# DRAM copies and casts moved between the stretches of a pass, an earlier last recurrence and 1 MB first loads in a hybrid decoder layer on eight cores

## The chip, the cores and the metric

The kernel runs as one program on the 8 NeuronCores of one Trainium2 chip. The metric is the device time of the slowest core in microseconds (us). Each core has TensorE (PE: matmuls), VectorE (DVE), ScalarE (ACT), GpSimd (POOL) and SyncE (SP). In this kernel SP and POOL issue all the DMAs. The program is the same on all cores; data tables say which tiles each core owns.

## The reference

One decoder layer on x of shape (2, 8192, 1024) in float32:

```python
x = x + 0.5 * rms_norm(swiglu(rms_norm(x, ffn1_pre_g), ffn1_w_gu, ffn1_w_down), ffn1_post_g)
y = hybrid_mixer(rms_norm(x, mix_pre_g), ...)       # RG-LRU channels || sliding-window attention, then w_o
x = x + rms_norm(y, mix_post_g)
x = x + 0.5 * rms_norm(swiglu(rms_norm(x, ffn2_pre_g), ffn2_w_gu, ffn2_w_down), ffn2_post_g)

def swiglu(x, w_gu, w_down):                        # d_ff = 2816
    gate, up = jnp.split(x @ w_gu, 2, axis=-1)
    return (silu(gate) * up) @ w_down

# hybrid_mixer: proj = h @ w_in; on 512 channels: conv (width 4), r, i = sigmoid(block_diag(..)),
# a = exp(8 * r * log_sigmoid(lam)), h_t = a_t * h_(t-1) + sqrt(1 - a_t^2) * i * xc, times gelu(gate_lru);
# on 8 heads of 64: attention over a window of 128 with sinks; both halves normed, then @ w_o
```

## The kernel before

**Tiles and passes.** The sequence of a batch row is cut into tiles of 512 tokens, held transposed as [128, 8, 512] (eight chunks m of 128 channels). A core works in passes, one tile through one FFN each. Pass 0 takes tiles 0 and 1 together through FFN 1 (every weight is used twice); the passes 2 to 17 take one tile each. A pass has a **gate stretch** of 22 gate units (`gu`: 8 matmuls for gate, 8 for up, L573 and L579) and a **down stretch** of 8 down units (`down`: 22 matmuls, L603, in two weight halves). Between these units a pass does the small steps of the mixer of earlier tiles. The last five passes (13 to 17) are the second FFN of the core's own tiles, with tile set A, B or 2 as weights (for A and B each core picks its own through a table).

**Steps.** For a tile t the *recurrence* is: `yend`/`yn` (norm of the FFN output), `yr` (VectorE, L980 and L983: scale and residual add, a pair for each m), `sq mx`, `fin mx`, `nr mx` (the norm that makes hnm), `hst` (hnm stored), then for four chunks c `lp` (projection, L559), `cv` (conv), `xb`, `lg` (gates, L634), `lm`, `ix`, `ls` (scan, L1073) and `hs` (h stored). The *attention* of an own tile i is `hg` (gather of hnm), `q`, `k`, `v`, `sc`, `ex`, `nm`, `tr`, `pv`; `hl` gathers h, `yc` multiplies it with the gelu gate `gp`; `ln` and `la` are the two norms. The *finish* is `op` (projection with w_o, L559), `fin o`, `or` (L1128 and L1132: scale and residual add), `zg` (gather of the residual). `sq f`, `fin f`, `nr f` are the pre-norm of the next FFN; `nr f` writes hnf (L1020), which the first gate unit of the next pass reads. A norm's sum goes over PE (L619), its Ln and Exp over ScalarE (L808, L811). For the last two own tiles (i = 3, 4) op, or and the pre-norm stand at the end of the passes 15 and 16, and the next pass's first gate unit needs them.

**What sets the order.** A table `PLACES` gives each step a place in units of the pass: 0 to 21 are the gate units, 22 to 29 the down units, 31 the next pass. `schedule` sorts all steps by place, and every engine's queue is made from that one list, in its order. Waits are semaphores on the exact step.

**Weights.** A ring of five slots in SBUF (`NSLOT`). Each use of a slot (a gate unit's 512 KB, a down unit's half of 352 KB, a projection's 256 KB) is asked for when the use five before it is done (`position`). In pass 0 GpSimd loads the float32 weights with a cast to bf16 (`cast_load`, L1174), and SP writes them back to DRAM; later passes load bf16 over SP (L1328), or over GpSimd where a core picks its set (L1187).

**Copies and casts in DRAM.** The other weights are cast from float32 to bf16 in DRAM (`chunk`, L1201: 56 casts from pass 2 on, six in a pass, at the slots of `cast_plan`). A cast waits for the gate matmuls of its unit, or the first half of its down unit. `xcopy` (L1287) copies the last three input tiles into z_save, from which `zg` gathers: three copies of 256 KB in each of the passes 2 to 9. An xcopy waits for nothing; it stands in GpSimd's queue where its place puts it, that is right behind the last cast ahead of it.

**Start.** SP issues sixteen tile loads of 256 KB (tiles 0 and 1), GpSimd the first cast load at once and the other four after `xld05`, the sixth of them.

Of the kernel before, what the change touches and what calls it, by code (L numbers as in the profile page):

```python
# [54 lines left out]
        [26.36, 26.38, 26.62], "sq f": [15.31, 20.71, 21.1, 21.31, 21.62, 21.87, 22.54, 23.06], "fin f": [25], "nr f":  # L55
        [29, 29.65, 29.78, 30.11]},
# [28 lines left out]
        25.25, 27.6], "ls": [20.85, 22.65, 25.65, 28.5], "hs": [25.4, 26.99, 27.23, 29.01], "yend": [.31], "yn":  # L85
        [.51], "q": [1.01, 1.01, 1.2, 1.31], "k": [2.11], "v": [1.01], "hl": [10.9], "sc": [3.9, 5.68, 6.84, 8.85,
# [9 lines left out]
        "yr": [.21, .37, .37, .37, .37, .37, .54, .7], "zst": [8.05, 8.85, 11.75, 12.95], "sq mx": [1.29, 1.8, 2.31,  # L96
# [3 lines left out]
        26.83], "ls": [20.65, 24.8, 26.35, 30.17], "hs": [23.7, 25.39, 28.25, 32.9], "yend": [.01], "yn": [-1.09],  # L100
        "q": [-1.42, .01, .9, 1.3], "k": [1.01], "v": [10.4], "hl": [1.61], "sc": [4.3, 5.62, 7.88, 9.33, 11.68,
# [12 lines left out]
        23.65, 27.97], "ls": [20.61, 22.59, 24, 28.18], "hs": [17.64, 20.34, 21.35, 22.23], "yend": [.81], "yn":  # L114
# [1420 lines left out]
```

## Time and profile before

| what | us |
|---|---|
| three runs | 2684.96, 2686.65, 3070.58 |
| median | 2686.65 |
| the profiled execution | 2684.93 |
| its spans, cores 0 to 7 | 2669.4, 2683.4, 2662.9, 2678.6, 2677.8, 2669.8, 2677.2, 2664.7 |
| mean granted clock of PE | 0.982 to 0.985 of full |
| busy on core 1, of 2683.4 | PE 2562.7, DVE 1544.6, ACT 1449.2, POOL 216.1 |

The profiled execution is told by its slowest core, core 1: the time is 1.5 us above that core's span. Every time in the views is counted from the span's start. An engine's "idle before" is the time without work ahead of an instruction, with what ended it. The profile's "issue to landing" is the time from a DMA instruction on its queue to its semaphore.

### The profile page before, as it was taken

Reading aid. Unit: us, or ns where it says so; the run is one execution under the profiler, and the core shown is the slowest. Engines: PE = TensorE matmul, PEld = TensorE weight load, DVE = VectorE, ACT = ScalarE, POOL = GpSimd, SP = SyncE. Lnnn points to the kernel's source line nnn. Section 1 sums busy time; section 2 is a strip of 40 time slices with the busy share of each in tenths; the row PEclk is TensorE's granted clock in tenths of the full one; section 3 lists DMA queues with packets and bytes.
Section 4 is the critical chain, followed back from the end, with each engine's and each line's share of the span. In section 5 each row is a group of like instructions: output and inputs, shape, how many; then the busy total and the mean of one; then the engine's idle time right before and its main releaser. Section 6 shows DMA issues by size and latency. Waiting matters only on the chain.

```text
span 2683.4 us, 41741 instructions; the slowest of 8 cores (2662.9 to 2683.4 us)
## 1 busy us (share of the span) xinstructions
PE 2562.7 (96%) x12120; PEld 1152.6 (43%) x12120; DVE 1544.6 (58%) x2468; ACT 1449.2 (54%) x2425; POOL 216.1 (8%) x262
## 2 busy tenths in 40 slices
PE   6999999999999999999999999999999999799797
PEld 2444444444444444444444444444444344244343
DVE  3330776465646465655555766766855666477352
ACT  3122585546463637373646585776764657457421
POOL 1110000000000000000000000012222212000000
PEclk9999999999999999999999999999999999899898
DMA  9976567676868676767877665556466665356344
GB/s 203 171 148 140 146 157 194 175 190 169 203 165 212 166 215 165 213 184 228 204 220 201 200 189 187 177 163 192 159 195 198 191 189 182 110 186 195 98 151 132
DMA packets 178971, 480.50 MB, mean 179 GB/s; under 512 B 27904, under 2 KB 36224, under 8 KB 175808
## 3 DMA queue, kind: packets, MB, share of 16 engines
q1 hardware_dynamic: 136800, 356.67, 43.1%
q0 software_dynamic: 41952, 121.16, 21.8%
q8 instruction: 107, 1.75, 0.3%
q14 instruction: 112, 0.92, 0.1%
HBM read 454.72 MB, written 93.06 MB: 204 GB/s over the span
## 4 chain that ended last, share of the span: by engine, by line
PE 82%; DMA 6%; DVE 5%; issue 3%; ACT 3%; SPq 0%; DVEq 0%; ACTq 0%; POOL 0%; POOLq 0%
PE ps L573 23%; PE ps L579 23%; PE ps L603 22%; PE ps L559 8%; PE ps L619 2%; DMA s_ring<-bd 2%; PE ps L591 1%; DMA s_X<-xs 1%; DMA s_ring<-bwin 1%; PE ps L634 1%; PE ps L692 1%; DVE s_hnf L1020 1%; PE ps L682 1%; DVE s_y L980 0%; DVE s_ycat L1128 0%
## 5 line engine op out<-in xcount | busy, mean ns | idle before, releaser
L573 PE MATMUL ps<-s_hnf,s_ring 128*128 128x512 bf16 x3168 | 766.3, 384 | 19.8 <-DVE s_hnf L1020 10.7
L579 PE MATMUL ps<-s_hnf,s_ring 128*128 128x512 bf16 x3168 | 755.2, 382 | 0.0
L603 PE MATMUL ps<-s_act,s_ring 128*128 128x512 bf16 x2992 | 669.7, 380 | 8.3 <-DMA s_ring<-bd 7.3
L741 ACT ACTIVATE s_sg<-ps 128x512 f32<-128x512 f32 x396 | 235.4, 595 | 513.2 <-PE ps L573 502.7
L966 DVE SCALAR_TENSOR_TENSOR s_sg<-s_sg,ps 128x512 f32<-128x512 f32 x396 | 271.2, 685 | 409.9 <-ACT s_sg L741 401.3
L573 PEld LDWEIGHTS ps<-s_hnf,s_ring 128*128 128x128 bf16 x3168 | 308.0, 98 | 406.4 <-issue 56.4
L579 PEld LDWEIGHTS ps<-s_hnf,s_ring 128*128 128x128 bf16 x3168 | 311.9, 98 | 378.9 <-issue 10.5
L603 PEld LDWEIGHTS ps<-s_act,s_ring 128*128 128x128 bf16 x2992 | 291.5, 98 | 364.1 <-issue 20.3
L972 DVE TENSOR_TENSOR s_act<-ps,s_sg 128x512 bf16<-128x512 f32 x374 | 258.8, 692 | 74.9 <-PE ps L579 49.3
L559 PE MATMUL ps<-s_hnm,s_ring 128*128 128x512 bf16 x832 | 194.9, 380 | 8.9 <-DVE s_hnm L1020 4.9
L795 ACT ACTIVATE s_sqn<-s_X 128x512 bf16<-128x512 f32 x256 | 156.4, 625 | 78.7 <-DVE s_X L983 49.8
L1020 DVE SCALAR_TENSOR_TENSOR s_hnf<-s_X,s_vec,s_rs_n 128x512 bf16<-128x512 f32 x136 | 93.2, 746 | 148.0 <-ACT s_rs_n L811 147.7
L750 ACT ACTIVATE s_y<-ps 128x512 f32<-128x512 f32 x136 | 80.2, 590 | 179.2 <-PE ps L603 179.2
L980 DVE SCALAR_TENSOR_TENSOR s_y<-s_y,s_gh,s_rs_y 128x512 f32<-128x512 f32 x136 | 101.4, 745 | 73.1 <-ACT s_rs_y L774 73.1
L559 PEld LDWEIGHTS ps<-s_hnm,s_ring 128*128 128x128 bf16 x832 | 80.8, 98 | 109.0 <-issue 13.8
L619 PE MATMUL ps<-s_sqn,s_ones 128*128 128x512 bf16 x328 | 87.6, 395 | 37.7 <-ACT s_sqn L795 29.4
L817 ACT ACTIVATE s_xl<-ps 128x512 f32<-128x512 f32 x64 | 38.1, 596 | 155.8 <-DVE s_xl L1027 117.3
L741 ACT ACT_TABLE_LOAD x72 | 92.4, 1283 | 32.3 <-PE ps L573 31.3
L1035 DVE SCALAR_TENSOR_TENSOR s_xc<-s_xl,s_vec,s_xc 128x512 f32<-128x512 f32 x128 | 96.1, 751 | 12.0 <-DVE s_xc L1035 0.5
L983 DVE TENSOR_TENSOR s_X<-s_X,s_y 128x512 f32<-128x512 f32 x128 | 88.6, 692 | 14.0 <-DVE s_y L980 0.9
L1020 DVE SCALAR_TENSOR_TENSOR s_hnm<-s_X,s_vec,s_rs_n 128x512 bf16<-128x512 f32 x120 | 83.5, 745 | 16.9 <-PE ps L559 10.2
L1187 POOL DMA_INDIRECT s_ring<-bgu,s_table x66 | 66.2, 1003 | 289.9 <-PE ps L579 135.2
(163 smaller groups left out, 2198.1 us busy)
## 6 DMA issues: line engine op xcount, KB each, us to landing
s_ring<-bgu SPq DMA_DIRECT2D x286, 512.0 KB
s_ring<-bd SPq DMA_DIRECT2D x208, 352.0 KB
s_ring<-bwin SPq DMA_DIRECT2D x114, 256.0 KB
s_X<-xs SPq DMA_DIRECT2D x96, 256.0 KB, 4.4
z_save<-s_X SPq DMA_DIRECT2D x32, 512.0 KB, 6.0
s_ring<-wgu POOLq DMA_DIRECT2D x22, 512.0 KB
bgu<-s_ring SPq DMA_DIRECT2D x22, 512.0 KB, 8.4
bgu<-wgu POOLq DMA_DIRECT2D x22, 512.0 KB, 9.1
```

The costliest lines, as they stand in the source:

```text
L559: ins = pe.matmul(bank[:, 0:rhs.shape[2]], lhsT=slot(key)[:, kk * 128:(kk + 1) * 128], rhs=rhs[:, kk, :], start=(kk == 0), stop=(kk == 7))
L573: ins = pe.matmul(bg[:], lhsT=w[:, kk * 256:kk * 256 + 128], rhs=hnf[s % 2][:, kk, :], start=(kk == 0), stop=(kk == 7))
L579: ins = pe.matmul(bu[:], lhsT=w[:, kk * 256 + 128:kk * 256 + 256], rhs=hnf[s % 2][:, kk, :], start=(kk == 0), stop=(kk == 7))
L603: ins = pe.matmul(bank[:], lhsT=w[:, kk % HJ * 128:(kk % HJ + 1) * 128], rhs=act_of(s, kk), start=(kk == 0), stop=(kk == NJ - 1))
L619: ins = pe.matmul(bank[:], lhsT=ones[:], rhs=sqn[kk][:], start=(kk == 0), stop=(kk == n - 1))
L741: ac.activation(out=sg[n % 2][:], in_=ps[2 * (n % 2)][:], func=AF.Tanh, scale=0.5).then_inc(*S["sig"](s, j))
L795: ac.activation(out=sqn[m][:], in_=src, func=AF.Square).then_inc(*S["osq"](kind, t, m))
L966: ve.scalar_tensor_tensor(out=sg[n][:], in0=sg[n][:], scalar=1.0, in1=ps[2 * n][:], op0=ALU.add, op1=ALU.mult).then_inc(*S["gmul"](s, j))
L972: ve.tensor_tensor(out=act_of(s, j), in0=ps[2 * n + 1][:], in1=sg[n][:], op=ALU.mult).then_inc(*S["act"](s, j))
L980: ve.scalar_tensor_tensor(out=ym, in0=ym, scalar=gh[:, g + m:g + m + 1], in1=rs[:], op0=ALU.mult, op1=ALU.mult).then_inc(*S["ya"](s, m))
L1020: ve.scalar_tensor_tensor(out=dst, in0=src, scalar=vec[:, col + kk:col + kk + 1], in1=rs_of(kind)[:], op0=ALU.mult, op1=ALU.mult).then_inc ...
L1035: ve.scalar_tensor_tensor(out=x_c[:], in0=xl[:, c, kk:kk + NT], scalar=cw(c, kk), in1=x_c[:], op0=ALU.mult, op1=ALU.add).then_inc(*S["cv"] ...
```

## The change

Three edits of the code and one of the table:

1. `xcopy` in the passes 2 to 9 moves from the places 26.36, 26.38, 26.62 (pass 2) and 8.94, 22.68, 23.07 (3 to 9) to 2.2, 6.2, 13.2. The slots of the casts are 0, 4, 8, 16, 23, 27 instead of 0, 4, 8, 21, 25, 29: the cast of place 21 (the last gate unit) moves to 16, those of down units 3 and 7 to 1 and 5.
2. The tiles 0 and 1 come in two loads of 1 MB each (four chunks m, 8 KB per partition) instead of eight of 256 KB; the first cast load now waits for the first of them and the other four for the second.
3. The recurrence of tile 15 begins in pass 15: its `yend`, `yn` and first `yr` have places below 0 in pass 16, that is before the end of pass 15, and all its steps stand three to five units earlier. In pass 15 all of `op` 3 and `fin o` stand ahead of down unit 7.
4. The other places of the passes 12 to 16 are new numbers too, most of them within one unit of the old.

```diff
     2: {
...
-        [26.36, 26.38, 26.62], "sq f": [15.31, 20.71, 21.1, 21.31, 21.62, 21.87, 22.54, 23.06], "fin f": [25], "nr f":
+        [2.2, 6.2, 13.2], "sq f": [15.31, 20.71, 21.1, 21.31, 21.62, 21.87, 22.54, 23.06], "fin f": [25], "nr f": [29,
...
     16: {
-        "yr": [.11, .21, .41, .9, 1.5, 1.5, 2.3, 2.5], "zst": [2.41, 8.28, 18.6, 21.35], "sq mx": [.4, .45, 1.57,
+        "yr": [-1.44, -1.14, -1.04, -0.44, -0.04, .16, .36, .76], "zst": [-0.64, 6.27, 6.92, 26.66], "sq mx": [.02,
...
-    slots = (0, 4, 8, 21, 25, 29)
+    slots = (0, 4, 8, 16, 23, 27)
     for n, chunk in enumerate(chunks):
         plan.setdefault((2 + n // 6, slots[n % 6]), []).append(chunk)
...
-                        ac.wait_ge(*S["xld%d%d" % (t % 2, m)][t])
+                        ac.wait_ge(*S["xld%d%d" % (t % 2, m if t > 1 else m // 4 * 4)][t])
...
+            po.wait_ge(*S["xld00"][0,])
             cast_load(0)
-            po.wait_ge(*S["xld05"][0,])
+            po.wait_ge(*S["xld04"][0,])
             for u in range(1, NSLOT):
                 cast_load(u)
...
+            def xload_half(t, m):
+                sp.dma_start(out=X[t][:, m:m + 4, :].rearrange("p a b -> p (a b)"),
+                             in_=xs[t][:, NT * m:NT * (m + 4)]).then_inc(*S["xld%d%d" % (t, m)](t))
...
-            for p in order[:8]:
-                xload(*p[1:])
-            for m in range(8):
-                xload(1, m)
+            for t in range(2):
+                for m in (0, 4):
+                    xload_half(t, m)
```

**GpSimd, pass 5 and the head of pass 6.** `bgu<-wgu` is a cast, `z_save<-xs` a copy. Before, the casts of slots 0, 4 and 8, a copy, the cast of slot 21, two copies, then the casts of slots 25 and 29 and pass 6's first three:

```order
L1201 DMA bgu<-wgu 256x1024 x3
L1287 DMA z_save<-xs 128x512
L1201 DMA bgu<-wgu 256x1024
L1287 DMA z_save<-xs 128x512 x2
L1201 DMA bgu<-wgu 256x1024 x5
L1287 DMA z_save<-xs 128x512
```

After, a copy stands behind each of the casts of slots 0, 4 and 8; the last row is the casts of slots 16, 23 and 27 and pass 6's slot 0:

```order
L1200 DMA bgu<-wgu 256x1024
L1286 DMA z_save<-xs 128x512
L1200 DMA bgu<-wgu 256x1024
L1286 DMA z_save<-xs 128x512
L1200 DMA bgu<-wgu 256x1024
L1286 DMA z_save<-xs 128x512
L1200 DMA bgu<-wgu 256x1024 x4
```

The pair of copies behind the last gate unit's cast is gone; each copy has a cast of the gate stretch ahead of it.

**TensorE, end of pass 15**, from the first `op` row (L559) to the first gate unit of pass 16 (L573). L603 is the last down unit, L591 the sum of squares for the FFN's post-norm, L619 `fin o` and `fin f`. Before:

```order
L559 MATMUL ps<-s_hnm,s_ring 128x512 x40
L603 MATMUL ps<-s_act,s_ring 128x512 x22
L591 MATMUL ps<-s_sqy,s_ones 128x512
L559 MATMUL ps<-s_hnm,s_ring 128x512 x24
L619 MATMUL ps<-s_sqn,s_ones 128x512 x16
L573 MATMUL ps<-s_hnf,s_ring 128x512 x8
```

After (line numbers one less):

```order
L558 MATMUL ps<-s_hnm,s_ring 128x512 x64
L618 MATMUL ps<-s_sqn,s_ones 128x512 x8
L602 MATMUL ps<-s_act,s_ring 128x512 x22
L590 MATMUL ps<-s_sqy,s_ones 128x512 x2
L618 MATMUL ps<-s_sqn,s_ones 128x512 x8
L572 MATMUL ps<-s_hnf,s_ring 128x512 x8
```

All eight projections (64 matmuls) and `fin o` moved ahead of the down unit, and `yend` (the second L591) ahead of `fin f`.

**VectorE, end of pass 15 into pass 16**, from the last `or` add (L1132) on. L980 and L983 are the `yr` pairs of tile 15, L1020 is `nr f` for tile 16, L966 and L972 the products of gate unit 16.0. Before:

```order
L1132 TENSOR_TENSOR s_X<-s_X,s_ycat 128x512
L1020 SCALAR_TENSOR_TENSOR s_hnf<-s_X,s_vec,s_rs_n 128x512 x8
L966 SCALAR_TENSOR_TENSOR s_sg<-s_sg,ps 128x512
L972 TENSOR_TENSOR s_act<-ps,s_sg 128x512
L980 SCALAR_TENSOR_TENSOR s_y<-s_y,s_gh,s_rs_y 128x512
L983 TENSOR_TENSOR s_X<-s_X,s_y 128x512
L980 SCALAR_TENSOR_TENSOR s_y<-s_y,s_gh,s_rs_y 128x512
```

After:

```order
L1131 TENSOR_TENSOR s_X<-s_X,s_ycat 128x512
L979 SCALAR_TENSOR_TENSOR s_y<-s_y,s_gh,s_rs_y 128x512
L982 TENSOR_TENSOR s_X<-s_X,s_y 128x512
L979 SCALAR_TENSOR_TENSOR s_y<-s_y,s_gh,s_rs_y 128x512
L982 TENSOR_TENSOR s_X<-s_X,s_y 128x512
L979 SCALAR_TENSOR_TENSOR s_y<-s_y,s_gh,s_rs_y 128x512
L982 TENSOR_TENSOR s_X<-s_X,s_y 128x512
L1019 SCALAR_TENSOR_TENSOR s_hnf<-s_X,s_vec,s_rs_n 128x512 x8
L979 SCALAR_TENSOR_TENSOR s_y<-s_y,s_gh,s_rs_y 128x512
```

Three `yr` pairs moved ahead of the eight rows of `nr f`.

## Rows read from the trace of the kernel before

**Rows 1.** the page: TensorE's busy time, share of the span, instructions

```profile
PE 2562.7 (96%) x12120; PEld 1152.6 (43%) x12120; DVE 1544.6 (58%) x2468; ACT 1449.2 (54%) x2425; POOL 216.1 (8%) x262
```

**Rows 2.** windows of core 1 by stretch (start:end, length, busy by engine, clock)

```profile
760.40:805.60 45.20, 42.26 (x196) 18.99 (x196) 21.41 (x35) 30.35 (x46) 1.11 (x2) 1.00 0.67 173
1406.00:1450.60 44.60, 42.37 (x196) 18.89 (x196) 21.33 (x35) 30.13 (x46) 3.59 (x5) 1.00 0.78 197
2245.20:2328.70 83.50, 68.58 (x335) 29.66 (x332) 32.01 (x52) 48.49 (x96) 15.19 (x14) 0.92 0.40 126
2328.70:2459.50 130.80, 122.40 (x597) 54.17 (x598) 99.04 (x165) 80.83 (x152) 1.89 (x2) 0.93 0.53 158
2459.50:2544.30 84.80, 68.18 (x311) 29.18 (x309) 27.57 (x45) 42.02 (x81) 1.88 (x2) 0.88 0.51 160
```

**Rows 3.** timeline, start of the run (start, us, engine, line, operation)

```profile
18.02 1.27 ACT L795 ACTIVATE s_sqn<-s_X 128x512 bf16<-128x512 f32 x2 [1.21 <-DMA s_X<-xs]
...
22.53 5.22 PE L573 MATMUL ps<-s_hnf,s_ring 128*128 128x512 bf16 x8 [2.51 <-DVE s_hnf L1020]
```

**Rows 4.** waits of TensorE over the whole run (total, times, longest)

```profile
PE ps L603 <- DMA s_ring<-bd: 7.3, 6, 2.9
```

**Rows 5.** waits of TensorE from 2328.7 to 2544 us (pass 16)

```profile
PE ps L573 <- DVE s_sg L966: 2.7, 1, 2.7
PE ps L591 <- ACT s_sqy L758: 2.5, 1, 2.5
PE ps L559 <- DVE s_hnm L1020: 2.1, 1, 2.1
```

**Rows 6.** timeline of GpSimd from 750 to 810 us (pass 5)

```profile
756.87 0.55 POOL L1201 DMA_DIRECT2D bgu<-wgu  x1 [51.16 <-PE ps L573]
757.42 1.20 POOL L1287 DMA_DIRECT2D z_save<-xs  x2
781.28 0.55 POOL L1201 DMA_DIRECT2D bgu<-wgu  x1 [22.66 <-PE ps L603]
```

**Rows 7.** issue to landing of the two z_save copies of 757 us

```profile
DMA to landing us min/median/max: 11.0/11.6/12.2
```

**Rows 8.** the chain of work from 755 to 775 us

```profile
758.21 12.32 DMA s_ring<-bd
```

**Rows 9.** timeline of TensorE, first gate units of pass 5

```profile
678.05 1.89 PE L573 MATMUL ps<-s_hnf,s_ring 128*128 128x512 bf16 x8
...
691.86 1.89 PE L573 MATMUL ps<-s_hnf,s_ring 128*128 128x512 bf16 x8
```

**Rows 10.** issue to landing of the cast issued at 676.8 us

```profile
DMA to landing us min/median/max: 13.0/13.0/13.0
```

**Rows 11.** the page, DMA issues: casts of 1 MB to 512 KB

```profile
bgu<-wgu POOLq DMA_DIRECT2D x22, 512.0 KB, 9.1
```

**Rows 12.** windows of core 1 within the start

```profile
6.00:12.00 6.00, 1.75 (x3) 0.31 (x3) 0.39 (x3) 1.89 (x3) 0.00 (x0) 1.00 0.97 179
12.00:14.00 2.00, 0.00 (x0) 0.00 (x0) 0.00 (x0) 0.37 (x1) 0.00 (x0) 1.00 1.05 321
```

**Rows 13.** issue to landing of 1 MB to and from hn_save

```profile
DMA to landing us min/median/max: 7.3/8.4/9.4
```

**Rows 14.** timeline, end of pass 15

```profile
2298.42 4.91 PE L603 MATMUL ps<-s_act,s_ring 128*128 128x512 bf16 x22 [0.97 <-DMA s_ring<-bd,s_table]
...
2312.25 0.75 DVE L1128 SCALAR_TENSOR_TENSOR s_ycat<-s_ycat,s_vec,s_rs_o 128x512 f32<-128x512 f32 x1 [23.85 <-ACT s_rs_o L811]
2313.11 0.69 DVE L1132 TENSOR_TENSOR s_X<-s_X,s_ycat 128x512 f32<-128x512 f32 x1
...
2327.82 5.39 DVE L1020 SCALAR_TENSOR_TENSOR s_hnf<-s_X,s_vec,s_rs_n 128x512 bf16<-128x512 f32 x8 [3.81 <-ACT s_rs_n L811]
```

**Rows 15.** the chain of work from 2440 to 2482 us (pass 16)

```profile
2452.25 7.55 DMA h_save<-s_hseq
...
2460.67 10.01 DMA s_ycat<-h_save,s_table
```

More of the change, by code:

```diff
@@ L54 @@
         [22.25, 23.82, 28.58, 30.91], "xload": [14.73, 15.12, 15.22, 15.22, 17.28, 18.18, 19.91, 21.39], "xcopy":
-        [26.36, 26.38, 26.62], "sq f": [15.31, 20.71, 21.1, 21.31, 21.62, 21.87, 22.54, 23.06], "fin f": [25], "nr f":
-        [29, 29.65, 29.78, 30.11]},
+        [2.2, 6.2, 13.2], "sq f": [15.31, 20.71, 21.1, 21.31, 21.62, 21.87, 22.54, 23.06], "fin f": [25], "nr f": [29,
+        29.65, 29.78, 30.11]},
     3: {
@@ L62 @@
         21.96, 25.97, 27.67], "ls": [21.05, 23.95, 27.05, 29.85], "hs": [22.4, 28.55, 30.9, 30.9], "yend": [.52],
-        "yn": [.41], "xload": [10.1, 10.82, 12.24, 12.24, 13.27, 14.29, 15.32, 16.94], "hg": [7.26], "xcopy": [8.94,
-        22.68, 23.07], "sq f": [15.6, 17.76, 18.92, 20.08, 21.24, 22.5, 23.56, 24.72], "fin f": [25.8], "nr f":
-        [24.94, 27.12, 27.86, 29.56]},
+        "yn": [.41], "xload": [10.1, 10.82, 12.24, 12.24, 13.27, 14.29, 15.32, 16.94], "hg": [7.26], "xcopy": [2.2,
+        6.2, 13.2], "sq f": [15.6, 17.76, 18.92, 20.08, 21.24, 22.5, 23.56, 24.72], "fin f": [25.8], "nr f": [24.94,
+        27.12, 27.86, 29.56]},
     11: {
@@ L80 @@
     12: {
[4 rows of a table removed]
-        25.25, 27.6], "ls": [20.85, 22.65, 25.65, 28.5], "hs": [25.4, 26.99, 27.23, 29.01], "yend": [.31], "yn":
-        [.51], "q": [1.01, 1.01, 1.2, 1.31], "k": [2.11], "v": [1.01], "hl": [10.9], "sc": [3.9, 5.68, 6.84, 8.85,
[9 rows of a table removed]
-        "yr": [.21, .37, .37, .37, .37, .37, .54, .7], "zst": [8.05, 8.85, 11.75, 12.95], "sq mx": [1.29, 1.8, 2.31,
[3 rows of a table removed]
-        26.83], "ls": [20.65, 24.8, 26.35, 30.17], "hs": [23.7, 25.39, 28.25, 32.9], "yend": [.01], "yn": [-1.09],
-        "q": [-1.42, .01, .9, 1.3], "k": [1.01], "v": [10.4], "hl": [1.61], "sc": [4.3, 5.62, 7.88, 9.33, 11.68,
[12 rows of a table removed]
-        23.65, 27.97], "ls": [20.61, 22.59, 24, 28.18], "hs": [17.64, 20.34, 21.35, 22.23], "yend": [.81], "yn":
[4 rows of a table removed]
-        "yr": [-0.89, -0.75, .01, .58, .71, .71, 2.16, 2.16], "zst": [-0.54, -0.49, 10.69, 16.78], "sq mx": [.3, .83,
[13 rows of a table removed]
-        "yr": [.11, .21, .41, .9, 1.5, 1.5, 2.3, 2.5], "zst": [2.41, 8.28, 18.6, 21.35], "sq mx": [.4, .45, 1.57,
[3 rows of a table removed]
-        "ls": [10.65, 12.35, 16.65, 20.46], "hs": [12.7, 16.19, 20.52, 20.7], "yend": [.02], "yn": [.11], "hg":
[9 rows of a table removed]
[4 rows of a table added]
+        25.35, 28.6], "ls": [20.85, 23.35, 25.75, 29.4], "hs": [26.99, 27.03, 28.9, 29.21], "yend": [.11], "yn":
+        [-1.69], "q": [-4.32, .21, 1.16, 1.16], "k": [-4.09], "v": [1.61], "hl": [13.2], "sc": [3.9, 5.68, 6.84, 8.85,
[8 rows of a table added]
+        "yr": [-1.53, .76, .76, .76, 2.14, 2.36, 3.58, 3.76], "zst": [2.25, 5.65, 9.75, 10.55], "sq mx": [1.19, 1.7,
[22 rows of a table added]
+        "yr": [-1.29, -1.15, -0.39, .18, .31, 1.76, 1.76, 1.81], "zst": [-8, -3.49, 12.48, 12.49], "sq mx": [.68, .73,
[13 rows of a table added]
+        "yr": [-1.44, -1.14, -1.04, -0.44, -0.04, .16, .36, .76], "zst": [-0.64, 6.27, 6.92, 26.66], "sq mx": [.02,
+        .4, .47, .97, 1.15, 1.15, 1.53, 1.63], "fin mx": [1.77], "nr mx": [1.09, 1.51, 1.92, 1.93], "hst": [1.81],
[12 rows of a table added]
     17: {
```

108 rows, old and new, of the table PLACES are left out of this document.

## The prediction

> **What bounds the kernel now.** Start with the page: TensorE (PE) is busy 2562.7 of 2683.4 us [rows 1], so an edit is worth only what it takes out of PE's 121 us of idle time, plus what it gives back of TensorE's half clock. I read the views in this order. First the windows by stretch, each cut at the first matmul of a stretch [rows 2]: in each row the stretch's length less "PE" is PE's idle time, and "PEclk" is the mean granted clock, where a mean of 0.92 means that 16% of the stretch ran at 1.2 GHz instead of 2.4. The reader should see three kinds of stretch. A down stretch of pass 5 takes 45.2 us with 2.9 idle, one of pass 10 takes 44.6 with 2.2 idle. Passes 15 and 16 are another thing: the last three rows, from 2245 to 2544 us, hold 14.9, 8.4 and 16.6 us of idle time at clocks of 0.92, 0.93 and 0.88. And there is the start, before the first gate matmul at 22.5 us [rows 3]. Then the waits of PE, to see who ends them: weights in the down stretches, in all 7.3 us in 6 waits [rows 4]; and in pass 16 VectorE and ScalarE [rows 5]. Last the chain of work and the timeline at those places.
>
> **Part 1: copies and casts leave the down stretch.** Per pass 2 to 9 the kernel issues six casts and three copies of 256 KB, all on GpSimd's queue. GpSimd waits only for a cast's gate, so the copies go out right behind the cast that stands ahead of them. In pass 5 a cast is issued at 756.87, and two copies at 757.42 [rows 6], just where the down stretch begins. The cast's neighbours pay: the copies land 11.0 and 12.2 us after issue [rows 7], and the weights for the second half of down unit 1, requested at 758.21, take 12.32 us [rows 8]. In the down stretch a half slot is asked for five half units ahead, some 12 us, so this is a stall of 2.9. After the change the two copies and this cast are gone from here, and single casts follow down units 1 and 5. Single casts stand behind down units 3 and 7 today (the first at 781.28 [rows 6]), and pass 5 shows no wait behind them: the 2.9 us of its stretch are all the one wait. So of the 7.3 us, all but pass 10's 2.2 [rows 2] should go: **-5.1 us** on this core.
>
> Where do they land? One copy now follows each of the casts at gate units 0, 4 and 8. What covers them is the lead of the ring: a gate unit's weights are asked for four units ahead, 678.05 to 691.86, so 13.8 us [rows 9]. The bound from the trace: the cast at 676.8 takes 13.0 us [rows 10], to 689.8, which leaves 2.1 us before unit 5 starts at 691.86. A copy behind it adds what two copies add to a cast's landing, halved. The later copy, whose issue is the second half of the 1.20 us from 757.42, lands 12.2 us after about 758.1, at 770.3; the cast ahead of them, with a cast's median of 9.1 [rows 11], at 756.9+9.1 = 766.0 [rows 6, 7]. That is 2.15 us for each copy. That would use the margin up and no more. Against that, the cast ahead of it in the queue moves from down unit 7 to unit 5, two units of 4.9 us earlier, where today it stands right ahead of the next pass's first. I take 0 us here; the bounds are 0 and the rival below.
>
> The Trainium skill (DMA: Bandwidth & Descriptors, Queues, rings and completion order) says that each DMA engine takes turns between the queues that have work, a packet at a time, so a transfer delays the weights beside it wherever it is put. The rows agree in that both kinds of stretch show the delay; by that rule alone nothing is gained but where the lead is longer, which is what the sum counts.
>
> Pass 10 is different. There the gather of the mixer's input (hg) stands ahead of the casts of slots 8 and 21 in GpSimd's queue and waits for the last gate unit, so both are issued together at the head of the down stretch, the 2.2 us. After the change slots 8 and 16 are held the same way, and the cast of slot 23 follows after one more down unit instead of three. Nearest row: 2.2 us for two. From 0 to +2.2; I take **+1**.
>
> **Part 2: the start.** Tile 0 comes in two loads of 1 MB instead of eight, and the first weight cast, which today is issued at once, waits for the first. Today the last two squares run from 18.02 at 0.63 us each, released by the last eighths' landing, and the first gate matmul starts at 22.53 [rows 3]. In 6 to 12 us, with that cast beside the tiles, the core moves 179 GB/s at full DMA share; in 12 to 14 us, without it, 321 [rows 12]. For a 1 MB transfer with 8 KB in a row per partition the nearest row is hn_save: 7.3 to 9.4 us [rows 13]. So the first half lands at 1.5+7.3 = 8.8 to 10.9, the second 3.3 us later at 321 GB/s: 12.1 to 14.2. Today the first gate matmul follows the last landing by about 4 us, with one square between; now four squares stand there, 1.9 us more, which makes 18 to 20. The other arm: the first weights are asked for at 8.8 to 10.9, and a cast takes 9.1 (median) to 13.0 us [rows 10, 11]: 18 to 24. The start is the later of the two: between 4.5 us earlier and 1.4 later. Later casts leave 2 to 4 us earlier too, so nothing behind is newly late. I take **-3**, near the fast end, since the first cast has few neighbours then.
>
> By the Trainium skill (DMA: Bandwidth & Descriptors, Bandwidth) a 1 MB load alone takes 6.15 us; with it the first half would be there at 7.7 and the start 4 to 5 us earlier.
>
> **Part 3: the end of pass 15.** Today PE does five op projections, then down 15.7, then three more, then the sum for the norm (fin o); the residual adds begin on VectorE at 2312.25, and the norm of tile 16 (hnf) at 2327.82, with PE almost idle between [rows 14]. After the change all eight projections and fin o stand ahead of down 15.7. fin o moves forward by down 15.7's 4.91 us, its wait of 0.97 and what little hides there: 5.9 us, and with it the chain of eight scale-and-add pairs, while down 15.7 now fills PE's gap. What is late next: three yr pairs of tile 15 stand on VectorE between the adds and hnf, at 0.75+0.69 us each (as the adds), some 4.4 us; VectorE sits idle 3.81 us there today [rows 14], so 0.6 is left over. Net 5.3 less 0.3 for evacuations in between: **-5** (bounds 0, if yr waits for its own norm, and -6).
>
> **Part 4: the last recurrence.** In pass 16 the chain runs from the last scan over the store of h (7.55 us) and its gather (10.01) to everything behind it on VectorE [rows 15], and PE waits 2.5 us at L591 for that. yr now starts before hnf 16 instead of behind gate unit 16.0, and every step of recurrence 15 is 3 to 5 units (3.45 us each and what is between) earlier, so the gather lands long before yc needs it: the 2.5 goes. So does the 2.1 at the first lp. The 2.7 at gate unit 16.3 (VectorE has four yr pairs ahead of the product) turns into a wait of PE for fin mx 15, now behind gate unit 1, with the last yr pair ahead of it: the same 3 us [rows 5]. GpSimd: hg 4 moves ahead of three op positions and waits for recurrence 15's norm; nobody behind it on GpSimd loads weights in pass 16, as those go over SP. SP: the store hst 15 is waited for five units earlier, and the weights behind it have the 13.8 us lead. Half clock: 7% and 12% below full in the two stretches (130.8 and 84.8 us [rows 2]) are about 19 us of lost matmul time at most; most hangs on the chain of adds at the end of the pass, which stays. I take 3 us back. Sum 2.5+2.1+3 = 7.6, **-8** rounded with small waits (bounds 0 and -12).
>
> The passes 12 to 14 have a new order too. I take 0; the bounds are one or two waits of the size of rows 5 either way, -3 to +4: SP's store of h from recurrence 11 now stands nearer to weights asked for behind it.
>
> **Sum.** -5.1 +1 -3 -5 -8 = -20.1 against the profiled execution's 2684.9 (span 2683.4): 2664.8. The median of before, 2686.65, lies 1.7 above that; I name **2666**. Own range of this case, from the bounds: 2652 to 2680.
>
> **The rivals.** (a) Waits change places: pass 16 is limited by VectorE, which has the same work in the same order between tighter neighbours, and the start hangs on the first cast. Then parts 2 and 4 give 0 to 2 and the rest stands: -5.1+1-5-1 = -10, **2677**. For it: VectorE is busy 99.04 of 130.8 us in the gate stretch of pass 16 [rows 2], and the 2.7 comes back in my own count. (b) The half clock gives more: without the waits of passes 15 and 16 ahead of the final chains, 8 us more, and the start its full 4.5: **2656** or below. (c) Slower: the gate stretches of passes 2 to 9 cannot hold the copies. It decides where cast and copy together take more than 13.8 us; the slowest row has 13.0 for the cast alone, and one copy adds 2.15, so a place that is as slow as that one stalls by 1.4 us. If all three places in all 8 passes did, 24x1.4 = 34 us: -15 (the other parts) +34 = **+19, 2706**. Against it: 9.1 is the median cast, and pass 5 has a copy behind the cast of slot 8 today with no wait in it. (d) It does not do what it says: the plan moves rows on the queues, but nothing that PE waits for; 2686.
>
> **How the numbers follow.** The forecast 0.58, (a) 0.22, (b) 0.10, (c) 0.05, (d) 0.05. The range reaches from (b) over (a) to 2684, which leaves out (c), (d) and the far end of (b): 2648 to 2684. About 2% (54 us) is what a measurement of this kernel can tell from no change. Faster by over 2% would need 2633: 0.02. Slower by over 2% would need 2740: 0.03. The same: 0.95.
>
> **What would show it.** In the changed kernel: no wait for s_ring<-bd in passes 2 to 9, and none for bgu at gate units 4 to 9 (rival c if there is); the first gate matmul at 19 to 20 us; in pass 15 the last down unit behind the projections and hnf 16 at about 2327.8 less 8 for what came before and 5 for itself; in pass 16 no wait behind the gather of h, and about 3 us at the sum for mx 15. I am wrong if the start or pass 16 keep their idle time, or if passes 12 to 14 grow by more than 4 us.

## The result and the profile after

Changed: 2666.14 us median of 6 runs (2663.05 to 2670.92); before, beside it on the same chip: 2684.59. The ratio is **0.9934, 95% interval 0.9920 to 0.9947**, so 17.7 us less. By 2% that is no difference; the interval lies clear of 1, so it is a real one, and the forecast of 2666 is met. It is met by a sum whose terms were partly wrong and cancel. Ratios, and medians over several runs, use here and below only the executions in which no die ran at a lower clock (the 3070.58 us from before is not among them). The profiled execution took 2666.96 us, its slowest core 2665.4. The rows below are core 1's (2664.6), as before; all lines from L559 on have numbers one lower than before.

The page's row on TensorE, which answers to [rows 1] (each page is of its run's slowest core, here core 2): busy 2554.5, 8.2 us less for the same 12120 matmuls, at a mean clock of 0.985 instead of 0.982, so that much goes with the clock, and the other 9.8 of the 18.0 us between the two slowest cores are idle time.

```profile
PE 2554.5 (96%) x12120; PEld 1151.6 (43%) x12120; DVE 1543.5 (58%) x2468; ACT 1443.4 (54%) x2421; POOL 213.6 (8%) x262
```

Windows of core 1, the same stretches as in [rows 2] and the gate stretch of pass 9 as the last (columns as there).

```profile
759.30:801.50 42.20, 42.20 (x197) 19.04 (x196) 21.50 (x35) 30.21 (x47) 1.10 (x2) 1.00 0.76 164
1408.80:1454.90 46.10, 42.31 (x195) 18.86 (x196) 21.27 (x35) 30.10 (x46) 3.59 (x5) 1.00 0.81 197
2242.90:2321.10 78.20, 68.42 (x336) 29.90 (x334) 36.66 (x59) 49.73 (x97) 13.83 (x14) 0.93 0.45 139
2321.10:2447.20 126.10, 119.17 (x592) 53.19 (x592) 97.44 (x164) 77.07 (x148) 2.83 (x3) 0.96 0.54 172
2447.20:2525.20 78.00, 64.56 (x313) 28.46 (x312) 24.98 (x40) 42.06 (x82) 0.94 (x1) 0.91 0.50 158
1190.10:1280.60 90.50, 87.68 (x398) 39.09 (x397) 52.75 (x83) 38.92 (x59) 4.40 (x7) 0.98 0.83 220
```

Pass 5's down stretch has lost its idle time (45.2 to 42.2), the three stretches of passes 15 and 16 are 5.3, 4.7 and 6.8 us shorter. Against that pass 10's down stretch is 1.5 us longer, and pass 9's gate stretch takes 90.5 us, where it took 86.0.

TensorE's waits over the whole run, those for weights in the down stretches ([rows 4]), for weights in the gate stretches, and the new one at the start:

```profile
PE ps L572 <- DMA s_ring<-wgu: 8.6, 1, 8.6
PE ps L572 <- DMA s_ring<-bgu: 6.8, 6, 2.7
PE ps L602 <- DMA s_ring<-bd: 3.8, 2, 2.1
```

The 7.3 us of waits for bd became 3.8, all in pass 10, and 6.8 us of waits for bgu are new. On this core the copies and casts brought nothing.

One core is little to read such small parts from. So I cut the trace of every core at the first matmul of each stretch and give the median core, with the range where it matters (of the six cores in each run whose trace has every matmul):

| stretch, us | before | changed |
|---|---|---|
| end of pass 0, from the span's start | 271.9 (269.4 to 272.6) | 268.9 (268.1 to 271.2) |
| passes 2 to 9, gate | 705.0 (704.4 to 705.1) | 707.4 (704.9 to 713.9) |
| passes 2 to 9, down | 339.2 (337.1 to 342.9) | 337.1 (337.1 to 338.9) |
| pass 10, down | 43.4 (42.1 to 45.8) | 46.4 (44.7 to 49.6) |
| passes 11 to 14 | 668.1 | 665.7 |
| pass 15, gate and down | 125.7 and 83.4 | 123.5 and 78.2 |
| pass 16, gate | 130.4 | 125.6 |
| pass 16, down | 79.2 (78.2 to 84.8) | 78.0 (78.0 to 78.7) |

### The profile page after: what moved, and what is told of

It is laid out like the page before. It is cut to its first block, busy times and chain, and to the rows that moved or that the text cites. A ratio compares the mean times of both kernels' runs of the same rounds, so it can differ in the third digit from the quotient of the medians.

```text
span 2665.4 us, 41726 instructions; the slowest of 8 cores (2650.5 to 2665.4 us)
## 1 busy us (share of the span) xinstructions
PE 2554.5 (96%) x12120; PEld 1151.6 (43%) x12120; DVE 1543.5 (58%) x2468; ACT 1443.4 (54%) x2421; POOL 213.6 (8%) x262
## 4 chain that ended last, share of the span: by engine, by line
PE 86%; DMA 5%; DVE 4%; ACT 3%; issue 2%; DVEq 0%; ACTq 0%; SPq 0%; POOLq 0%; POOL 0%
PE ps L602 25%; PE ps L572 23%; PE ps L578 23%; PE ps L558 8%; PE ps L618 2%; DMA s_ring<-bgu 2%; PE ps L590 1%; PE ps L633 1%; PE ps L681 1%; DMA s_ring<-bgu,s_table 1%; DVE s_y L979 1%; PE ps L691 1%; DVE s_X L982 1%; DVE s_hnf L1019 1%; DMA s_ring<-bd 1%
## 5 line engine op out<-in xcount | busy, mean ns | idle before, releaser
L965 DVE SCALAR_TENSOR_TENSOR s_sg<-s_sg,ps 128x512 f32<-128x512 f32 x396 | 271.2, 685 | 413.5 <-ACT s_sg L740 412.9
L1034 DVE SCALAR_TENSOR_TENSOR s_xc<-s_xl,s_vec,s_xc 128x512 f32<-128x512 f32 x128 | 96.1, 750 | 12.1 <-DVE s_xc L1034 0.5
L1072 DVE TENSOR_TENSOR_SCAN s_hseq<-s_a_t,s_hsin,s_i_t 128x512 f32<-128x512 f32 x64 | 82.2, 1284 | 16.3 <-DMA h_save<-s_hseq 7.5
## 6 DMA issues: line engine op xcount, KB each, us to landing
bgu<-wgu POOLq DMA_DIRECT2D x22, 512.0 KB, 11.2
```

Of the source, the lines that this page charges most:

```text
L965: ve.scalar_tensor_tensor(out=sg[n][:], in0=sg[n][:], scalar=1.0, in1=ps[2 * n][:], op0=ALU.add, op1=ALU.mult).then_inc(*S["gmul"](s, j))
```

## The experiments

All ratios are to the kernel before on the same chip, with their 95% intervals; the undivided change has 0.9934 [0.9920, 0.9947].

### Each part alone

e1_copies, the kernel before with this:

```
-    slots = (0, 4, 8, 21, 25, 29)
+    slots = (0, 4, 8, 16, 23, 27)
 2: -"xcopy": [26.36, 26.38, 26.62]    +"xcopy": [2.2, 6.2, 13.2]
 3: -"xcopy": [8.94, 22.68, 23.07]     +"xcopy": [2.2, 6.2, 13.2]
```

> The kernel before, with only the copies and casts of passes 2 to 10 moved (the six slots after gate units 0, 4, 8 and down units 0, 7, 11 of the half-unit count, and the copies at gate units 0, 4 and 8). Theory A (my forecast): the waits for bd in the down stretches of passes 2 to 9 go and nothing comes in their place: 5 us less on a core that had them, 1 us more in pass 10, ratio 0.998 to 0.999. Theory B (from the trace of the changed kernel): the copy behind a cast shows as waits of 0.7 to 2.8 us for bgu in the gate stretches of passes 5 to 9, 1 to 9 us a core, and pass 10 grows by 2 to 7 us, so on the slowest core the part gives nothing: ratio 0.999 to 1.002, the time within 2 us of before.

The slots are written wrongly in that text: they are gate units 0, 4, 8 and 16 and down units 1 and 5. Measured: **1.0007 [0.9982, 1.0032]**. Passes 2 to 9 take 1043.0 us in the median core (before 1044.3), but pass 10's down stretch 49.3 (before 43.4). The ratio's interval reaches from 5 us less to 9 us more; the median core's whole span, over all runs, is 2676.8 against 2669.5: 7 us longer, of which pass 10 is 6. Theory B, and a little worse than it: the part costs more than it brings.

e2_start has only the 1 MB loads and the two waits of the first casts:

> The kernel before, with only the start changed (tiles 0 and 1 in 1 MB loads, the first weight cast waiting for the first of them, the others for the second). Theory A (forecast): the first gate matmul comes 3 us earlier, at 19 to 20 us, 3 us less in all. Theory B (from the trace of the changed kernel): the first cast lands 12 to 15 us after it is issued, since the other casts and the second half travel beside it, so the first gate matmul comes 1 to 2 us later than before (22.6 to 24.9), and what is gained, 1 to 3 us by the end of pass 0, comes from the steps behind it. Theory C: nothing is gained by the end of pass 0; the 3 us seen there come from chance between executions.

Measured: 0.9992 [0.9982, 1.0002]. First gate matmul at 22.9 us in the median core (before 21.6), end of pass 0 at 269.5. But the kernels e1, e3, e4 and e11, whose start is the old one, end pass 0 at 269.6, 268.9, 269.7 and 270.7. So the 3 us of the first table (271.9 to 268.9) are mostly chance. With all kernels that share a start, the new one (268.9 in the median of five) is 0.8 us ahead of the old (269.7): nearer to theory C than to the others.

e3_last has only the order of passes 15 and 16 (tables 15 and 16 of the diff), e11_pass15 only that of pass 15. Table 16 alone was not run, so what pass 16 gives is e3 less e11.

> The kernel before, with only the order of passes 15 and 16 of the changed kernel. Theory A (forecast): 5 us less in the down stretch of pass 15, 8 less in pass 16, in all -13, about 2672. Theory B (from the two traces): -5.2 in the down stretch of pass 15, -2 in its gate stretch, -5 in the gate stretch of pass 16, -1 to -7 in its down stretch, in all -13 to -19. Theory C (rival a): the waits of pass 16 change places and only the 5 us of pass 15 are left: 2680.

> The kernel before, with only the order of pass 15 of the changed kernel (pass 16 keeps its own, and the last recurrence begins where it did). Theory A (forecast): the end of pass 15 gives 5 us in its down stretch (83.4 to 78.2) and pass 16 keeps its 130.4 and 79 to 84 us: 2678. Theory B: pass 15 gives the 5.2 and 2 more in its gate stretch, and pass 16's gate stretch gives some of its 5 us here already, since it starts with what pass 15 left: 2674 to 2677.

Measured: e3 **0.9936 [0.9921, 0.9950]**, as much as the whole change; e11 0.9970 [0.9958, 0.9981]. In e11 pass 15 gives all it has (down stretch 77.3), and pass 16 nothing: 130.7. Windows of core 1, pass 15 down and pass 16 gate, first of e11:

```profile
2240.10:2317.50 77.40, 68.36 (x335) 29.77 (x332) 32.75 (x52) 48.47 (x95) 13.82 (x14) 0.93 0.42 137
2317.40:2448.30 130.90, 122.50 (x597) 54.11 (x598) 99.06 (x165) 80.86 (x152) 2.83 (x3) 0.93 0.51 160
```

and the same two of e3:

```profile
2242.30:2320.50 78.20, 68.15 (x337) 29.81 (x334) 36.66 (x59) 49.70 (x97) 13.86 (x14) 0.95 0.43 139
2320.50:2445.40 124.90, 118.54 (x593) 53.11 (x593) 97.46 (x164) 77.28 (x148) 2.83 (x3) 0.96 0.54 174
```

By the ratios, about 8 us are pass 15's and 9 us the earlier recurrence's, within some 3 and 5 us. By the stretches of the median core the recurrence gives less: 6.2 us in pass 16's gate stretch (130.7 to 124.5) and 0.2 in its down stretch. Of the 6.0 us in the gate stretch of pass 16 on core 1 (130.9 to 124.9) idle time gives 2.0 by these rows (8.4 to 6.4), and 4.0 is PE's busy time (122.50 to 118.54) for nearly the same number of matmuls, at a clock of 0.96 instead of 0.93.

The trace shows where that clock went. In the kernel before (core 1), the gate stretch of pass 16 has three pieces at half clock behind its first matmuls, about 10 us in all (first three rows, columns as in [rows 2]). TensorE's waits there end at 2346.39 (2.7 us, at s_sg), 2365.58 (2.1, at the first lp) and 2436.44 (1.4); each piece begins within such a wait or at most 1.6 us behind it. In e3 (last row), with the 2.7 and the 1.4 gone and none above 2.1, the clock is full from 2329.4 to the end of the stretch:

```profile
2345.90:2349.20 3.30, 2.81 (x7) 1.02 (x8) 3.06 (x5) 1.60 (x3) 0.00 (x0) 0.50 0.80 326
2366.40:2369.70 3.30, 3.30 (x9) 1.22 (x8) 1.64 (x4) 0.60 (x1) 0.00 (x0) 0.50 0.99 369
2438.10:2441.40 3.30, 3.30 (x9) 1.22 (x8) 2.99 (x6) 1.85 (x4) 0.00 (x0) 0.50 0.64 256
2329.40:2445.40 116.00, 110.19 (x577) 50.76 (x575) 89.60 (x152) 73.75 (x143) 2.83 (x3) 1.00 0.57 183
```

It is no fixed price: the same wait of 2.0 us at the first lp has such a piece behind it on core 1 of the changed kernel and none on core 1 of e3.

e4_mid has only the order of passes 12 to 14:

> The kernel before, with only the order of passes 12 to 14 of the changed kernel. Theory A (forecast): no change, within -3 to +4 us. Theory B (from the two traces): passes 11 to 14 take 2 to 3.5 us less, most of it in pass 12, and the gate stretch of pass 15 is 1 to 3 us shorter, since it begins with less left over: -3 to -5 in all.

Measured: **0.9975 [0.9966, 0.9985]**, 6.7 us, where I had forecast nothing, and more than theory B's 3 to 5. Passes 11 to 14 take 664.2 us in the median core (before 668.1; pass 11 grows by 3.9, pass 12 shrinks by 5.4 and pass 13 by 2.0), and pass 15's down stretch 82.4 (83.4). In pass 12 of the kernel before TensorE waits for this in the gate stretch (core 1):

```profile
PE ps L559 <- DMA s_ring<-bwin: 1.8, 1, 1.8
PE ps L634 <- issue: 1.5, 1, 1.5
PE ps L692 <- DVE s_pr L1117: 1.5, 1, 1.5
```

and of the changed kernel only for this:

```profile
PE ps L691 <- DVE s_pr L1116: 1.4, 1, 1.4
```

### What the copies and casts cost, and where

e5_nocopies: the changed kernel, with e1's edit undone.

> The changed kernel, with the copies and casts of passes 2 to 10 put back to where they stood before. Theory A (forecast): the copies gave 4 us, so this is 4 us slower than the changed kernel, 2670. Theory B (from the run with the copies moved alone, which gave nothing): what they gave in the down stretches they took back in the gate stretches of passes 5 to 9 (up to 7 us on a core) and in pass 10 (3 to 7 us); without them the kernel is 2 to 8 us faster than the changed one: 2658 to 2664, pass 10's down stretch back at 42 to 46 us and up to 5 us of waits for bd in passes 2 to 9 again.

Measured: 0.9923 [0.9898, 0.9949]. That interval takes in the changed kernel's 0.9934; the median core's span, over all runs, is 2650.5 against 2658.2 for the changed kernel, on another chip. Theory B again, 7 to 8 us, from the other side; pass 10 gives half of it (42.7 against 46.4).

e6_hg changes one number, the place of the gather in the table of passes 3 to 10:

```
-"hg": [7.26]
+"hg": [21.5]
```

> The changed kernel, with one number changed: the gather of the mixer's input (hg) stands on GpSimd's queue behind gate unit 21 of pass 10 instead of behind unit 7, so that the casts of slots 8 and 16 are no longer held behind it. Theory B: the growth of pass 10 (down stretch 46.4 us in the median core against 43.4 before) is the two casts that are released together with the gather; the down stretch falls to 42 to 44 us and nothing else moves: 3 us less, 2663. Rival: it is the gather of 1 MB itself, and the cast of slot 23 behind it, that delay the weights, so the 46 us stay.

Measured: **0.9906 [0.9890, 0.9922]**, pass 10's down stretch 42.1 us in every core: 4.3 less in the median core, where 3 were expected. By the ratio it is 7 to 8 us; the stretches show no other part that changed by more than 1.2. GpSimd in pass 10 of the changed kernel (core 1), and TensorE there:

```profile
1407.24 1.02 POOL L1247 DMA_INDIRECT s_hnf<-hn_save,s_table  x1 [67.41 <-PE ps L578]
1408.53 1.00 POOL L1249 DMA_INDIRECT s_hnp<-tail_save,s_table  x1 [0.27 <-issue]
1409.52 1.50 POOL L1200 DMA_DIRECT2D bd<-wd  x2
1416.68 0.68 POOL L1200 DMA_DIRECT2D bd<-wd  x1 [5.65 <-PE ps L602]
...
1422.68 2.53 PE L602 MATMUL ps<-s_act,s_ring 128*128 128x512 bf16 x11 [1.68 <-DMA s_ring<-bd]
1429.91 2.53 PE L602 MATMUL ps<-s_act,s_ring 128*128 128x512 bf16 x11 [2.10 <-DMA s_ring<-bd]
```

GpSimd waits 67 us for the last gate unit, then lets out two casts at once, and the third 7 us later. The same place in e6: the casts of slots 8 and 16 went out in time, one cast follows.

```profile
1372.73 0.68 POOL L1200 DMA_DIRECT2D bd<-wd  x1 [30.53 <-PE ps L572]
1395.82 1.02 POOL L1247 DMA_INDIRECT s_hnf<-hn_save,s_table  x1 [22.41 <-PE ps L578]
1397.11 0.99 POOL L1249 DMA_INDIRECT s_hnp<-tail_save,s_table  x1 [0.27 <-issue]
1405.28 0.74 POOL L1200 DMA_DIRECT2D bd<-wd  x1 [7.18 <-PE ps L602]
```

The gather and the cast behind it are still there, so the rival is out: it was the held casts. (This also removes what the kernel before lost there, 1.3 us in the median core.)

e7_hgslots: e6 with the old six slots. e10_slot12: e9 (below) with the cast of slot 16 at unit 12. Both ask where the new waits of the gate stretches come from.

> As the last one (gather behind gate unit 21), and the casts in the old six slots (gate units 0, 4, 8 and 21, down units 3 and 7) with the copies in their new places. Theory B1: the waits at gate unit 19 of passes 5 to 8 (0.5 to 1.6 us each) come from the cast after gate unit 16, where the weights of the last recurrence's projections take part of the ring; they are gone here, and what is left are waits at gate unit 9 where SP is late. Theory B2: they come from the copies, and stay. For the down stretch: the single cast after gate unit 21 has no copies behind it, so no wait for bd comes back (42.1 us in each pass); if the cast alone does it, about 2.9 us per core come back. In all 2 to 5 us less than the changed kernel by B1.

> As the last one, and the cast of slot 16 moved to gate unit 12. Theory B1 (the cast after gate unit 16 stalls gate unit 19, because there the ring is shared with the weights of the recurrence's projections and the lead is 11.5 us instead of 13.8): the waits at gate unit 19 go. The cast then stands 4 units behind that of slot 8 and its copy: if these are through by then, no wait comes; the weights of gate unit 13 have 2.9 to 3.9 us of slack in the changed kernel. Gain 0.5 to 1.5 us a core, too little for the median to show. Rival: four casts in a row, 13.8 us apart, with a copy behind three of them, fill the queues, and gate units 12 to 14 wait instead.

Measured: e7 0.9914 [0.9893, 0.9935], e10 0.9914 [0.9899, 0.9928]. The changed kernel waits at gate unit 19, on core 1 in passes 5, 6 and 7 (pass 6, TensorE, and the answer for the weights' request at 864.4, which goes out 1.4 us after the cast of slot 16):

```profile
875.91 1.89 PE L572 MATMUL ps<-s_hnf,s_ring 128*128 128x512 bf16 x8 [1.33 <-DMA s_ring<-bgu]
...
DMA to landing us min/median/max: 11.3/11.3/11.3
```

A landing of 11 to 12 us was known from before [rows 7, 8]. The lead was not: at unit 19 it is 10.2 us (864.4 to the end of unit 18 at 874.6) and not 13.8, since the lp weights share the ring there.

The wait at unit 9 of pass 9, the 2.7 us on core 1, has a short lead too, from another cause. Its weights are asked for at 1212.04 and land 12.0 us later, but unit 8 ends at 1221.5, a lead of 9.5. Ahead of that request SP's queue has a store of the tile (L1384) that waits for VectorE's residual adds: 11.4 us in three such waits around here (first row, SP's waits from 1198 to 1213 us). A landing of 12.0 us would have fitted into 13.8. The kernel before asks as late (1213.68, with unit 9 at 1223.00) and does not wait there: the short lead is old, and the copy's share in the landing is new.

```profile
SPq L1379 <- DVE s_X L982: 11.4, 3, 5.1
1211.57 0.32 SPq L1384 DMA_DIRECT2D z_save<-s_X  x1
1212.04 9.94 SPq L1328 DMA_DIRECT2D s_ring<-bgu  x5
DMA to landing us min/median/max: 12.0/12.0/12.0
```

In e7 no core waits at unit 19, and no wait for bd comes back in passes 2 to 9 (337.1 us in every core), so a cast without copies behind it does not stall a down stretch. But nothing is gained by it: unit 9 of pass 9 waits on five of the six cores, 0.6 to 2.2 us, two of them wait up to 0.7 us at units 5, 6 or 8 too, and the gate stretches take 707.1 us, where e6 has 706.2. In e10 the waits moved instead of going: they are now at units 16 to 18, up to 2.9 us each, and two cores need 714 and 716 us for the gate stretches. The rival is right for e10 in kind; it had named units 12 to 14.

e12_oldplaces is e9 with all copies and casts in their old places:

> The version with the gather behind gate unit 21 and the first cast at once, but with all copies and casts of passes 2 to 10 in the places of the kernel before. Theory A (forecast): the places are worth 5 us by themselves, so this is slower than the same version with the new places (ratio 0.9904) by 4 to 5 us: 0.992. Theory B (from the runs so far): passes 2 to 9 take 1044 us in the median core with either set of places (the down stretches give what the gate stretches take), and pass 10's down stretch is 42.1 us with either once the gather stands late; so the ratio is 0.9900 to 0.991 and the places are worth nothing, or 1 us.

Measured: **0.9902 [0.9885, 0.9919]**, against 0.9904 for e9 with the new places. Passes 2 to 9 take 1043.7 and 1042.1 us, pass 10 42.1 in both. Theory B: what the places are worth cannot be told from nothing. Over the kernels here the median core's passes 2 to 9 take 1043.1 to 1046.4 us with the seven that have the old places and 1042.1 to 1044.5 with the five that have the new: the middle ones are 1043.9 and 1043.0.

The Trainium skill (DMA: Bandwidth & Descriptors, Queues, rings and completion order) says that each DMA engine takes turns between the queues that have work, a packet at a time. The traces agree in that the delay shows at either place: in the median core the same copies and casts cost about 2 us in the down stretches (339.2, and 337.1 without them) or up to 2.4 in the gate stretches (705.0 to 707.4).

### The start

e8_cast0 and e9_both are the changed kernel and e6, each with the wait of the first cast left away:

```
-            po.wait_ge(*S["xld00"][0,])
             cast_load(0)
```

> The changed kernel, with the first weight cast issued at once, as before, instead of behind the first half of tile 0 (the tiles still in 1 MB loads). Theory B: in the changed kernel the first gate matmul (22.6 to 24.9 us) waits for this cast, which lands 14.7 us after its issue at 10.1, while the norm is ready at 18.6. Issued 8 us earlier it lands earlier but makes the tile later: the two halves together move at the 179 GB/s of before instead of over 300, so the norm is ready at about 20 to 21 and the first gate matmul comes at 20 to 22, 2 to 3 us earlier, and as much less by the end of pass 0. Rival: what bounds pass 0 is the arrival of all the casts and tiles together, so the end of pass 0 stays where it is (268 to 270 us).

> The changed kernel with both findings: the gather behind gate unit 21 of pass 10, and the first weight cast issued at once. If the two are independent (one is the down stretch of pass 10, one the start), their gains add: the first alone gave a ratio of 0.9906 and the second 0.9923 where the changed kernel has 0.9934, so 0.9934 less 0.0028 less 0.0011, 0.9895, about 2655. Rival: the slowest core is another one each time, and what pass 10 gives on one core is already most of what can be had: 0.9906, no better than the first alone.

Measured: e8 0.9923 [0.9908, 0.9937], e9 **0.9904 [0.9890, 0.9919]**, the fastest with e12. The end of pass 0 is at 266.3 and 266.5 us, 2.5 us before the changed kernel's. By the slowest core e9's gain over e6 (0.9906) is not measurable, and the sum of the two gains (0.9895) is not reached; in the median core it is 2 us (2648.5 against 2650.8). The start of the changed kernel, GpSimd, ScalarE and TensorE of core 1, and the landing of that cast:

```profile
9.65 2.19 ACT L794 ACTIVATE s_sqn<-s_X 128x512 bf16<-128x512 f32 x4 [3.60 <-DMA s_X<-xs]
10.13 0.74 POOL L1173 DMA_DIRECT2D s_ring<-wgu  x1 [7.83 <-DMA s_X<-xs]
13.39 2.19 ACT L794 ACTIVATE s_sqn<-s_X 128x512 bf16<-128x512 f32 x4 [1.55 <-DMA s_X<-xs]
17.91 5.39 DVE L1019 SCALAR_TENSOR_TENSOR s_hnf<-s_X,s_vec,s_rs_n 128x512 bf16<-128x512 f32 x8 [10.79 <-ACT s_rs_n L810]
24.94 3.57 PE L572 MATMUL ps<-s_hnf,s_ring 128*128 128x512 bf16 x8 [8.63 <-DMA s_ring<-wgu]
...
DMA to landing us min/median/max: 14.6/14.6/14.6
```

The halves land at 9.6 and 13.3, and VectorE's part of the norm begins at 17.9. Before, it began here:

```profile
21.63 2.74 DVE L1020 SCALAR_TENSOR_TENSOR s_hnf<-s_X,s_vec,s_rs_n 128x512 bf16<-128x512 f32 x4 [15.03 <-ACT s_rs_n L811]
```

That is 3.7 us earlier (3.0 in the median core, 20.7 to 17.7), and then TensorE waits for weights. In e8, with the cast issued at 2.3, the first gate matmul is at 21.3, and what it waits for is still the cast:

```profile
21.25 3.44 PE L572 MATMUL ps<-s_hnf,s_ring 128*128 128x512 bf16 x8 [4.08 <-DMA s_ring<-wgu]
```

## Why the sum was right and some of its steps wrong

**Copies, down stretch: -5.1.** Right on core 1 in kind and size: no wait for bd in passes 2 to 9. But core 1 was the slowest core of that execution in part because it had these waits (the other part is in pass 16); three of the six cores had none, and the median core gives 2.1.

**Copies, gate stretch: 0.** This failed, and with it a sign that I had named: there should have been no wait for bgu at gate units 4 to 9, and there is one at unit 9. The landings were no longer than I had bounded (11.3 and 12.0 us against 15.15 for cast and copy). What was wrong is the lead: I took 13.8 us for every unit, and it is 10.2 at unit 19, where lp weights share the ring, and 9.5 at unit 9 of pass 9, where SP's store stands ahead of the request. Both are in the trace of the kernel before. It is rival (c) at a small scale: +2.4 us in the median core of this execution, up to +9 on one, instead of 34, since 0 to 6 places a core stall and not 24. In the four other kernels with the same places (e1, e6, e8, e9) it is 0 to 1.2 in the median core. (Rival (c)'s own sum is off too. It counts a place as 1.4 us late by starting the 15.15 us at the weights' request, where Part 1 starts them at the cast and comes out even; and its "-15" leaves out the -5.1, which these stalls would not touch: +14, not +19.)

**Pass 10: +1.** Too small. I found the mechanism (casts held behind the gather) but priced it at half of what two casts cost today. The third cast, 7 us behind instead of 18, meets the other two: 46.4 to 49.3 us against 43, +3 to +6 in the median core. The one number changed in e6 was there to be found by the same reasoning.

**Start: -3.** Too large: about 1 us is left. I predicted the landings well (first half 8.8 to 10.9, measured 9.6; second 12.1 to 14.2, measured 13.3) and took the wrong arm: the cast takes 14.6 us, above my bound of 13.0, with tile 1's 2 MB beside it. "The first gate matmul at 19 to 20" is wrong: 22.9 in the median core and 24.9 on core 1, 2.4 us later than before, past my bound of 1.4. By my own sign ("if the start keeps its idle time") I was wrong here. What the milestone hides: before, unit 0 runs from 22.53 to 31.2, its first eight matmuls paced by the norm's steps; in e2 it runs from 22.54 to 27.9, since the norm was done when the weights came. In the median cores unit 0 ends at 29.1 to 30.8 in the five kernels with the old start and at 28.2 to 29.0 in the five with the new one.

**End of pass 15: -5.** Right, and in its mechanism: -5.2 in the down stretch, e11 even -6.1. VectorE on core 1 does what was forecast, the adds from 2303.82, three yr pairs, then the norm of tile 16, now with 0.46 us idle instead of 3.81 [rows 14]:

```profile
2303.82 0.75 DVE L1127 SCALAR_TENSOR_TENSOR s_ycat<-s_ycat,s_vec,s_rs_o 128x512 f32<-128x512 f32 x1 [17.75 <-ACT s_rs_o L810]
2315.50 0.74 DVE L979 SCALAR_TENSOR_TENSOR s_y<-s_y,s_gh,s_rs_y 128x512 f32<-128x512 f32 x1
2316.70 0.69 DVE L982 TENSOR_TENSOR s_X<-s_X,s_y 128x512 f32<-128x512 f32 x1 [0.46 <-DVE s_y L979]
2320.22 5.38 DVE L1019 SCALAR_TENSOR_TENSOR s_hnf<-s_X,s_vec,s_rs_n 128x512 bf16<-128x512 f32 x8
```

Not in the sum: pass 15's gate stretch, 2 us less.

**Last recurrence: -8.** Near in size (9 by e3 less e11, 6 by the median core, 11.5 on core 1), other in its make-up. The waits in pass 16 that answer to [rows 5]; the first of them ends the stretch before and was 3.3:

```profile
PE ps L572 <- DVE s_hnf L1019: 4.1, 1, 4.1
PE ps L558 <- DVE s_hnm L1019: 2.0, 1, 2.0
PE ps L681 <- ACT s_vtok L886: 1.0, 1, 1.0
PE ps L681 <- ACT s_kT L879: 0.9, 1, 0.9
```

The 2.5 behind the gather of h is gone, as forecast: the gather is issued 98 us into the pass (2419.51) instead of 132 [rows 15]. The 2.1 at the first lp stayed, which I had counted as gone; the 2.7 at s_sg did not become 3 us at mx 15 (1.1 there) but waits of about 1 us. For the half clock I took 3 us. On core 1 PE's busy time falls by 3.2 in the gate stretch (122.40 to 119.17) and 3.6 in the down stretch (68.18 to 64.56), but in the median core by 3.0 and 0.4: 3 was right there. The 3.6 goes with the L591 wait. On core 1 of the kernel before, 6.6 us at half clock follow it (2479.1 to 2485.7), and the two cores with such a wait take 84.8 and 83.5 us for this down stretch, the other four 78 to 79. Pass 16 on core 1 kept most of its idle time, 20.4 of 25.0 us.

**Passes 12 to 14: 0, bounds -3 to +4.** Missed: 2 to 4 us there in the median core (2.4 in the first table, 3.9 in e4), 6.7 by the ratio of e4. I had bounded it and not worked it out, though the waits of pass 12 were in the trace.

In sum, by the part runs: +2 (e1) -2 -17 -7 = -24, where the whole gives -18; the intervals of the parts, 3 to 7 us to either side, take that in. So it is partly luck that the total came out: the copies, pass 10 and the start gave about 9 us less than I had counted, and pass 15's gate stretch and passes 12 to 14, which I had put at nothing, made up for much of it. (The two profiled executions differ by 15 us in the median core, 2673.8 to 2658.5, and by 18 in the slowest, by which the time is told.) Rival (a) was right that the start hangs on the first cast and that one wait of pass 16 comes back as others; it fell on the size, as the orders of passes 15 and 16 gave 17 and not 6.

## What to carry to other kernels

When work is moved off a queue's busy place, work out the lead of every unit at the new place, with all that shares the ring there, and look at what stands ahead of it in its in-order queue: one waiting gather cost more than all the copies. Where cores differ by chance, read a small term from all cores: the slowest one is the one that has the waits, and removing them may be worth no more than the median's share. A wait of 1.4 to 2.7 us inside a dense stretch can cost more than its length, where the clock falls behind it.

## What the runs showed of the hardware

On the pages of the slowest cores, the median cast of 1 MB to 512 KB goes from 9.1 us [rows 11] to 11.2 from issue to landing (below), with the same size and other neighbours. Much of that is the choice of the core. Over the eight cores of the one execution this median is 7.4 to 9.1 us before (8.2 in the middle) and 7.9 to 11.3 in the changed kernel (10.2 in the middle); in e1, e6, e8 and e9, with the same places, the middle is 8.8 to 9.6.

```profile
bgu<-wgu POOLq DMA_DIRECT2D x22, 512.0 KB, 11.2
```

At the start a cast issued 7.8 us earlier (2.3 instead of 10.1) lands only about 3.7 us earlier on core 1: the first gate matmul, which waits for it in both, starts at 21.25 instead of 24.94. By that it is some 18 us in flight instead of 14.6, beside the tile loads. The tile's second half is there 0.9 us later for it (14.2 against 13.3), much less than I had expected of 179 against 321 GB/s [rows 12]; in the median core the norm begins 0.3 us later (18.0 against 17.7).
